# Weights stored in load order, the identity fetched apart from the masks, fewer filler matmuls

**Trace summary.** The page is one execution under the profiler, slowest core; times in us unless marked ns, Lnnn a source line. Parts: engine busy times, 40 slices in busy tenths (PEclk is TensorE's granted clock), DMA queues, the critical chain, the costliest instruction groups (busy, mean ns, idle before and its releaser), DMA issues.

```text
span 2536.0 us, 35279 instructions
## 1 busy us (share of the span) xinstructions
PE 1792.4 (71%) x13132; PEld 854.1 (34%) x13132; DVE 1641.0 (65%) x3836; ACT 970.4 (38%) x2654; POOL 972.5 (38%) x896
## 2 busy tenths in 40 slices
PE   7997979897876869556765566766986655555554
PEld 5876666543542215112221122221643311111111
DVE  1534457768998666577766776764377666766665
ACT  2411147535344333335533453453334433433333
POOL 3014123334334434444444444442033444454442
PEclk9999989999998869677887787887998877687777
DMA  8269769999999999999999999998369999999997
GB/s 316 100 246 335 266 247 370 387 394 403 363 370 419 417 416 376 418 421 414 421 417 421 418 418 419 416 388 353 129 267 420 420 421 421 417 413 421 418 414 292
DMA packets 182700, 938.58 MB, mean 370 GB/s; under 512 B 18160, under 2 KB 35440, under 8 KB 83200
## 3 DMA queue, kind: packets, MB, share of 16 engines
q0 software_dynamic: 114912, 808.16, 77.9%
q1 hardware_dynamic: 67616, 128.15, 13.9%
HBM read 935.10 MB, written 1.15 MB: 369 GB/s over the span
## 4 chain that ended last, share of the span: by engine, by line
DMA 41%; PE 32%; DVE 11%; issue 6%; ACT 5%; POOL 5%; DVEq 0%; POOLq 0%; SPq 0%; ACTq 0%
DMA arena<-in_experts,expert_cur 37%; PE ps L2026 11%; PE ps L1225 11%; DVE arena L2108 5%; POOL arena L1932 4%; DMA wring<-in_ev_w_in 3%; ACT diag L1952 2%; PE ps L1237 2%; PE ps L1772 2%; ACT coef L1948 1%; PE ps L1250 1%; PE ps L1450 1%; PE ps L1810 1%; ACT acts L1947 1%; DVE straight L1986 1%
## 5 line engine op out<-in xcount | busy, mean ns | idle before, releaser
L2026 PE MATMUL ps<-arena,diag 64*64 64x512 f32 x6144 | 988.9, 772 | 632.3 <-ACT diag L1952 628.5
L1932 POOL DMA_INDIRECT arena<-in_experts,expert_cur x768 | 903.7, 1177 | 1299.0 <-PE ps L2026 992.6
L2108 DVE CUSTOM_DVE_ANT_0 arena<-arena 128x1024 f32<-128x1024 f32 x768 | 943.1, 1229 | 573.6 <-DMA arena<-in_experts,expert_cur 561.6
L2026 PEld LDWEIGHTS ps<-arena,diag 64*64 64x64 f32 x6144 | 242.2, 160 | 1280.7 <-ACT diag L1952 926.2
L1947 ACT ACTIVATE acts<-dots 128x2 f32<-128x2 f32 x384 | 78.1, 203 | 1028.7 <-DVE dots L2108 1020.2
L1952 ACT ACTIVATE diag<-consts,coef 128x128 f32<-128x128 f32 x768 | 266.1, 393 | 12.5
L1948 ACT ACTIVATE coef<-acts,gate_cur 128x1 f32<-128x1 f32 x768 | 184.8, 288 | 12.6
L1225 PE MATMUL ps<-wring 128*128 128x256 f32 (+2 forms) x568 | 149.8, 417 | 11.8 <-DMA wring<-in_ev_w_in 11.1
L1225 PEld LDWEIGHTS ps<-wring 128*128 128x128 f32 x568 | 102.9, 200 | 75.1 <-issue 58.7
L1225 PE MATMUL ps<-arena,wring 128*128 128x256 f32 (+1 forms) x576 | 117.1, 363 | 6.4 <-issue 5.6
L1225 PEld LDWEIGHTS ps<-arena,wring 128*128 128x128 f32 x576 | 101.1, 200 | 24.3 <-issue 12.4
(11 more groups left out here) (378 smaller groups left out, 1828.3 us busy)
## 6 DMA issues: line engine op xcount, KB each, us to landing
wring<-in_w_mod SPq DMA_DIRECT2D x18, 2048.0 KB, 9.5
wring<-in_ev_w_in SPq DMA_DIRECT2D x14, 1024.0 KB, 40.2
arena<-in_w_mod SPq DMA_DIRECT2D x6, 2048.0 KB, 10.4
wring<-in_ev_w_in SPq DMA_DIRECT2D x6, 2048.0 KB, 12.6
arena<-in_experts,expert_cur POOLq DMA_INDIRECT x768
wring<-in_p_w_q SPq DMA_DIRECT2D x5, 2048.0 KB, 22.4
wring<-in_ev_w_out SPq DMA_DIRECT2D x3, 2048.0 KB, 50.4
wring<-in_od_w_out SPq DMA_DIRECT2D x2, 2048.0 KB, 9.3
```

The lines of the kernel that those rows point to most:

```text
L1932: nc.gpsimd.indirect_dma_start(ring[:, k % RING, :], None, table, bass.IndirectOffsetOnAxis(ap=expert_cur[:, par, k:k + 1], axis=0),).then ...
L2026: last = nc.tensor.matmul(ps[rows_of(o), sum_bank(G // PH, i, c), :], diag[rows_of(i), slot, rows_of(i)], ring[rows_of(i), slot, D + 512 * ...
L2108: ins = nc.vector.tensor_tensor_reduce(out=ring[:, slot, 0:D], in0=ring[:, slot, 0:D], in1=place, scale=1.0, scalar=0.0, op0=ALU.mult, op1 ...
```

**Starting point.**

| what | value |
|---|---|
| time, median of 3 runs | 2543.5 us |
| profiled execution, time / span | 2537.83 / 2536.0 us |
| busy: PE / DVE / ACT / POOL | 71% / 65% / 38% / 38% |
| HBM read | 935.10 MB, 369 GB/s over the span |
| software queue (gathers) | 114912 packets, 808.16 MB |
| hardware queue (weights and others) | 67616 packets, 128.15 MB |
| chain that ended last | DMA 41%, PE 32%, DVE 11% |

**Reference program.**

```python
for i in range(2):
    mod_x = split(silu(c) @ w_mod[i] + b_mod[i], 6); mod_c = ...   # c_ctx
    hx = modulate(rms_norm(x, norm1[i]), mod_x[0], mod_x[1]); hc = ...
    if i == 0:                      # proj = h @ w_in; conv; gdn; @ w_out
        yc, s_f, s_b = even_mixer(hc, ev_w_in, ..., ev_w_out, zero, zero)
        yx, _, _ = even_mixer(hx, ev_w_in, ..., ev_w_out, s_f, s_b)
    else:
        yx = attention(hx, hc, od_w_in, w_uq, w_ukv) @ od_w_out
    x = x + mod_x[2] * yx
    hx2 = modulate(rms_norm(x, norm2[i]), mod_x[3], mod_x[4])
    x = x + mod_x[5] * peer(hx2, p_w_q[i], p_keys[i], p_u[i], p_v[i])
    # the same for ctx in the first layer
return rms_norm(x, norm_f)

# peer: 8 heads, 16 of 16,384 experts for each head and token
act = gelu(einsum('td,thkd->thk', h, u_tab[idx]))
out = einsum('thk,thkd->td', gate * act, v_tab[idx])
```

**Change tried.** The host stores each weight in the order in which it is loaded, so that a load reads one contiguous run of each partition. The identity (64 KB) is fetched alone by GpSimd's queue; the masks follow behind the first chunk of `w_in` on SyncE's queue, and the tokens of x behind the fourth. TensorE waits for the identity alone, and for the masks at the first product that reads one. The filler matmuls go from 4, 4, 4, 4, 4 to 3, 3, 3, 1, 3.

```diff
-            k, n = src.shape[1], src.shape[2]
-            dst = weight_slot(slot)[:, 0:k * n].rearrange("p (k n) -> p k n", k=k)
-            sp.dma_start(dst, src).then_inc(w_landed[slot], 16)
+            sp.dma_start(weight_slot(slot), src).then_inc(w_landed[slot], 16)
...
-                src = ktiles(T["ev_w_in"], 512 * c + 256 * half, 512 * c + 256 * half + 256)
-                dst = half_slot(i).rearrange("p (k n) -> p k n", k=KT)
-            sp.dma_start(dst, src).then_inc(half_landed[i % 4], 16)
+            src = T["ev_w_in"][c][:, 2048 * half:2048 * half + 2048]
+            sp.dma_start(half_slot(i), src).then_inc(half_landed[i % 4], 16)
...
+                    if s == 0:
+                        pe.wait_ge(masks_landed, 16)
...
-                sp.dma_start(w_ab, ktiles(T["ev_w_in"], 3584, 3600)).then_inc(w_ab_landed, 16)
-                sp.wait_ge(x_landed, 16)
-                sp.dma_start(x[:, 2:4, :], T["x"].rearrange("(t p) d -> p t d", p=P)).then_inc(x_landed, 16)
-                for c in W_IN_ORDER:
-                    load_weight(sp, ("w_in", c), ktiles(T["ev_w_in"], c * 512, (c + 1) * 512))
+                sp.dma_start(small[:, 672:800], T["w_ab"]).then_inc(w_ab_landed, 16)
+                for i, c in enumerate(W_IN_ORDER):
+                    load_weight(sp, ("w_in", c), T["ev_w_in"][c])
+                    if i == 0:
+                        sp.dma_start(consts[:, P:], T["consts"][:, P:]).then_inc(masks_landed, 16)
+                    if i == 3:
+                        sp.wait_ge(x_landed, 16)
+                        sp.dma_start(x[:, 2:4, :], T["x"].rearrange("(t p) d -> p t d", p=P)).then_inc(x_landed, 16)
...
-                pool.dma_start(consts[:, :], T["consts"]).then_inc(consts_landed, 16)
+                pool.dma_start(const(IDENT), T["consts"][:, 0:P]).then_inc(ident_landed, 16)
...
-                pe.wait_ge(consts_landed, 6 * 16)
+                pe.wait_ge(ident_landed, 16)
                 for t in range(2):
                     norm_pe(pe, "m0", t, hbuf0[0][:, t, :])
                 for n in range(1, N_COLUMNS):
-                    keep_busy(5, 4)
+                    keep_busy(5, 3)
                     mod_pe(pe, n)
                     column_pe(pe, n - 1)
-                keep_busy(5, 4)
+                keep_busy(5, 1)
                 column_pe(pe, N_COLUMNS - 1)
-                keep_busy(5, 4)
+                keep_busy(5, 3)
...
-                load_late(sp, "kv1", w_kv1, ktiles(T["od_w_in"], QL, QL + KVL + ROPE))
+                load_late(sp, "kv1", w_kv1, T["w_kv1"])
```

More of the change, by code:

```diff
@@ L557, in build @@
         consts_landed = sem("consts_landed")
+        ident_landed = sem("identity_landed")
+        masks_landed = sem("masks_landed")
         c_landed = sem("c_landed")
@@ L739, in w_in_block @@
             if s == 0:
-                w = weights(eng, ("w_in", c)).rearrange("p (k n) -> p k n", k=KT)
-                return w[:, :, b * P:(b + 1) * P]
-            w = half_weights(eng, c, b // 2).rearrange("p (k n) -> p k n", k=KT)
+                w = weights(eng, ("w_in", c))[:, 2048 * (b // 2):2048 * (b // 2) + 2048]
+            else:
+                w = half_weights(eng, c, b // 2)
+            w = w.rearrange("p (k n) -> p k n", k=KT)
             return w[:, :, (b % 2) * P:(b % 2 + 1) * P]
-        def ktiles(w, lo, hi):
-            return w.rearrange("(k p) n -> p k n", p=P)[:, :, lo:hi]
         def heads(ap):
@@ L895, in mixer_dma @@
             for c in range(2):
-                load_weight(sp, ("w_out0", s, c), ktiles(T["ev_w_out"], c * 512, (c + 1) * 512))
+                load_weight(sp, ("w_out0", s, c), T["ev_w_out"][c])
             wait_stored(sp, 5)
@@ L904, in mixer_dma @@
             for c in range(2):
-                load_weight(sp, ("w_q0", s, c), ktiles(T["p_w_q"][0], c * 512, (c + 1) * 512))
+                load_weight(sp, ("w_q0", s, c), T["w_q0"][c])
             if s == 1:
@@ L1816, in load_mod @@
                     i, c = MODS[n]
-                    load_weight(sp, ("mod", i, c), ktiles(T["w_mod"][i], c * 512, (c + 1) * 512))
+                    load_weight(sp, ("mod", i, c), T["w_mod"][i, c])
                 sp.dma_start(sTin, T["c_cols"]).then_inc(c_landed, 16)
@@ L1867, in _ @@
                     modulated_act(act, 0, t)
-                act.wait_ge(consts_landed, 6 * 16)
+                act.wait_ge(consts_landed, 5 * 16)
                 whole(qkv_act(act, 0))
@@ L1881, in _ @@
                     modulated_dve(dve, 0, t)
-                dve.wait_ge(consts_landed, 6 * 16)
+                dve.wait_ge(consts_landed, 5 * 16)
+                dve.wait_ge(masks_landed, 16)
                 whole(qkv_dve(dve, 0))
@@ L2199, in load_late @@
         def load_late(sp, name, dst, src):
-            sp.dma_start(dst.rearrange("p (k n) -> p k n", k=src.shape[1]), src).then_inc(late_landed[name], 16)
+            sp.dma_start(dst, src).then_inc(late_landed[name], 16)
         def late_weights(pe, name, where, k):
@@ L2564, in _ @@
                 peer_gate_dma(sp)
-                load_late(sp, "kv1", w_kv1, ktiles(T["od_w_in"], QL, QL + KVL + ROPE))
-                load_late(sp, "ukv", w_ukv, ktiles(T["ukv"], 0, HC * (NOPE + VD)))
+                load_late(sp, "kv1", w_kv1, T["w_kv1"])
+                load_late(sp, "ukv", w_ukv, T["ukv"])
                 sp.dma_start(lat_gain[:, 0:QL], T["q_norm"].partition_broadcast(P)).then_inc(bc_landed["lat",], 16)
@@ L2574, in _ @@
                 sp.wait_ge(product.sem, product.count(("ckvT", 1)))
-                load_late(sp, "q_1", w_q_1, ktiles(T["od_w_in"], 0, QL))
+                load_late(sp, "q_1", w_q_1, T["w_q_1"])
                 sp.wait_ge(product.sem, product.count(("v", 2, 1)))
-                load_late(sp, "uq_r", w_uq_r, ktiles(T["uq_rope"], 0, HC * ROPE))
-                load_late(sp, "uq_n", w_uq_n, ktiles(T["uq_nope"], 0, HC * NOPE))
+                load_late(sp, "uq_r", w_uq_r, T["uq_rope"])
+                load_late(sp, "uq_n", w_uq_n, T["uq_nope"])
             @block.gpsimd
@@ L2622, in _ @@
                 tile_summed(sp, NTOK - 1)
-                load_late(sp, "ukv_3", w_ukv_3, ktiles(T["ukv"], 0, HC * (NOPE + VD)))
-                load_late(sp, "uq_n3", w_uq_n3, ktiles(T["uq_nope"], 0, HC * NOPE))
-                load_late(sp, "uq_r3", w_uq_r3, ktiles(T["uq_rope"], 0, HC * ROPE))
+                load_late(sp, "ukv_3", w_ukv_3, T["ukv"])
+                load_late(sp, "uq_n3", w_uq_n3, T["uq_nope"])
+                load_late(sp, "uq_r3", w_uq_r3, T["uq_rope"])
                 sp.wait_ge(product.sem, product.count(("lkv", 3)))
-                load_late(sp, "out1_0", w_out1[0], ktiles(T["od_w_out"], 0, 512))
+                load_late(sp, "out1_0", w_out1[0], T["od_w_out"][0])
                 sp.wait_ge(product.sem, product.count(("lq", 3)))
-                load_late(sp, "out1_1", w_out1[1], ktiles(T["od_w_out"], 512, 1024))
-                load_late(sp, "q1_0", w_q1[0], ktiles(T["p_w_q"][1], 0, 256))
+                load_late(sp, "out1_1", w_out1[1], T["od_w_out"][1])
+                load_late(sp, "q1_0", w_q1[0], T["w_q1_0"])
                 sp.wait_ge(product.sem, product.count(("st", 1)))
@@ L3038, in _ @@
                 sp.wait_ge(product.sem, product.count(("sc", UNITS - 1)))
-                load_late(sp, "q1_1", w_q1[1], ktiles(T["p_w_q"][1], 256, 512))
+                load_late(sp, "q1_1", w_q1[1], T["w_q1_1"])
                 sp.wait_ge(product.sem, product.count(("out1", 3, 0)))
-                load_late(sp, "q1_2", w_q1[2], ktiles(T["p_w_q"][1], 512, 1024))
+                load_late(sp, "q1_2", w_q1[2], T["w_q1_2"])
                 sp.wait_ge(product.sem, product.count(("out1", 3, 1)))
@@ L3080, with by_rows, by_columns @@
     a = {k: np.asarray(v) for k, v in inputs.items()}
+    def by_rows(w):
+        return w.reshape(-1, P, w.shape[1]).transpose(1, 0, 2).reshape(P, -1)
+    def by_columns(w, n=512):
+        return np.stack([by_rows(w[:, c:c + n]) for c in range(0, w.shape[1], n)])
+    w_in = a["ev_w_in"][0]
+    w_in_chunks = np.stack([by_rows(w_in[:, 3072:3584]) if c == 6 else
+                            np.concatenate([by_rows(w_in[:, 512 * c + lo:512 * c + lo + 256]) for lo in (0, 256)], 1)
+                            for c in range(7)])
+    w_in_odd, w_q1 = a["od_w_in"][0], a["p_w_q"][1]
     consts, iota, rope = constants()
@@ L3090 @@
         "c_cols": np.stack([a["c_ctx"].reshape(KT, P), a["c"][0].reshape(KT, P)], 2).transpose(1, 0, 2).reshape(P, 2 * KT),
-        "w_mod": a["w_mod"], "b_mod": a["b_mod"].reshape(2, 6, D),
+        "w_mod": np.stack([by_columns(w) for w in a["w_mod"]]), "b_mod": a["b_mod"].reshape(2, 6, D),
         "norms": np.stack([a["norm1"], a["norm2"]], 1),
-        "ev_w_in": a["ev_w_in"][0],
+        "ev_w_in": w_in_chunks, "w_ab": by_rows(w_in[:, 3584:]),
         "conv_w": np.concatenate([a["ev_a_conv"][0], a["ev_qkv_conv"][0]], 1).reshape(3, 16, P).transpose(2, 1, 0),
```

(11 more changed lines are left out.)

**Outcome.** New time over old: 0.9894, so faster.

The changed kernel takes 2517.6 us (median of four runs, 2509.28 to 2522.06) beside 2539.13 us for the kernel before: a ratio of 0.9894 with a 95% interval of 0.9866 to 0.9921.

What follows compares the result with a forecast made beforehand. TensorE was taken to bound the kernel until the first expert gathers, DMA bytes per second from about 380 us. Start 12, middle 11 and later layer 1 sum to 24 us saved: 2519 us, 8 times in 10 between 2498 and 2537.

Steps and rivals of the forecast that it cites:

- the middle term: Stages with weights loading beside gathers: half of a 5.5% lower DMA rate, over 420 us, gives back about 11 us.
- The start: Up to the first input product: fewer fillers, earlier weights and a dropped wait save 12 us, all on the path.
- Seven fillers: Before the first input product: seven of twenty filler matmuls removed, at 0.86 us each, save 6.0 us.
- The wait for the last small constant: At the start: TensorE's wait for that constant, 1.2 us by the trace, goes.
- The terms for earlier weights: At the start: constants leaving the queue ahead of modulation weights save some 2.5 us; wider rows may bring 2 us.
- Earlier landing itself is worth little: Middle: TensorE waited only 11.1 us for these input weights, and bytes that come first push gathers back.
- The later layer: Weight loads of the later layer may give 1 us.
- The clock as the way to a slower kernel: First stage: uncovered weight waits lower TensorE's clock; five groups cost 34 us, ending near 2554 us; slower by over 0.5%: 0.04.

**Why the prediction was right, and where its sum was not.**

It forecast 2519 us, 24 us less than before; measured were 2517.6 us, 21.5 us less by the medians (ratio 0.9894, interval 0.9866 to 0.9921). That the totals agree so closely is in part luck: the terms below, read from one profiled execution of each kernel, add up to 15.8 us, and the middle term came near its size for another reason than the one given.

**The main cause** is the layout, together with one wait that the layout would otherwise have made expensive. The layout with TensorE waiting for the constants' matrices alone took 2522.17 us beside 2545.3 (ratio 0.9911), close to the whole change. The layout alone took 2541.53 us beside 2546.55 (0.9979), since its first input product came at 60.08 us for 44.89; the rest of the change with row-major weights took 2541.09 us beside 2546.55 (0.9971). Added up the two parts give 0.5%; together they give 1.06%. With the layout and that one wait made shorter the first expert gather was issued 7.8 us earlier, and from there to the last gather of the first layer it took 11.3 us less (1394.3 for 1405.7 us), as TensorE no longer waits 11.1 us there for weights that land late.

**The start, forecast at 12 us, gave 8.5** at the first input product (36.43 for 44.89 us) and 6.6 at the first gather (333.87 for 340.51 us). Two other kernels with this start issued the first gather at 333.10 and 330.23 us, so the gain there is 6.6 to 10.3 us. Two terms were mis-sized:
- *Seven fillers at 0.86 us, 6.0 us, "all on the path".* With the twenty fillers put back into the changed kernel the first product came 4.55 us later, not 6.0, as without the seven TensorE waits 1.1 us for a weight chunk and for ScalarE. The first gather was then issued at 333.68 us, for 330.23 to 333.87 with thirteen. Part of the gain goes at the first input products, 96 records that took 17.54 us with twenty fillers put back and 20.98 after the change, where the granted clock was 0.50, the 1.2 GHz level, for 5.9 us. But they took 19.3 us in the two other kernels with this start, and 19.23 us in the kernel before, whose granted clock was 0.69 over 5.4 us there with all twenty fillers. So how much of the 4.55 us is paid back, and whether fewer fillers are the cause, stays open; by the first gather the seven fillers are worth between nothing and 3.5 us, and the whole time (ratio 0.9905 with twenty, 0.9894 with thirteen) does not resolve it.
- *The wait for the last small constant, 1.2 us.* That was its price beside row-major weights. Beside wide rows the constant landed 20.4 us after its issue for 7.5, and TensorE waited 14.9 us for it. Dropping the wait is worth 17.2 us at the first product with the new layout. The term was read from a profile in which the other half of the change was not yet made.

The terms for earlier weights, 2.5 us for the constants out of the way and perhaps 2 for wider rows, gave 2.9 together: the first modulation product began at 11.73 for 14.66 us. With row-major weights and the constants out of the way it began at 12.34 us, so the first term was right and wider rows added 0.6.

**The middle, forecast at 11 us, gave 8.5** in the pair of profiles, measured from the first to the last gather that is issued in the first layer (the gather stage). Over all kernels that had no late halves of `w_in` put in on purpose, the stage took 1405.7 and 1409.8 us with row-major weights, and 1393.4, 1394.3, 1397.2 and 1398.0 us with weights in load order, 12.0 us between the means. The size was right, the reason was not. The prediction took half of a 5.5% lower rate over 420 us. Some of that is there: at a full DMA share the rate was 409 GB/s with short rows and 421 with wide ones, 2.9%, but only over the some 112 us in which such halves loaded (404 to 476 and 500 to 540 us), which makes 3.2 us. Most of the 5.5% was not the rows' doing: over 536 to 802 us the rate was 386 GB/s before, and over the same work after the change (528 to 791 us) 388. The Trainium skill, "DMA: Bandwidth & Descriptors", section "Specifications", has transfers at line rate from 512 bytes. By that, rows of 1 KB would cost nothing; beside gathers the total was 2.9% lower with them, and the measurement decides.

The step that failed is *"Earlier landing itself is worth little"*, argued from TensorE's 11.1 us of waits and from full DMA engines. The times at which GpSimd issued the gathers show it. How many us later than in the changed kernel a gather was issued, counted from each kernel's first:

| kernel | 40th | 50th | 60th | 70th | 512th, the last |
|---|---|---|---|---|---|
| before | -4.6 | 1.9 | 2.1 | 8.1 | 8.5 |
| row-major weights, the rest changed | -4.6 | 1.5 | 1.6 | 12.3 | 12.6 |
| changed, x mixer's halves in short rows | -4.5 | 8.3 | 10.0 | 19.8 | 16.4 |
| changed, wide halves held up | 7.5 | 22.3 | 34.3 | 64.8 | 60.4 |

While short rows load, the gathers are ahead at first, as the weights get less of the engines: 4.6 us at the 40th. Then each wait of TensorE costs. The kernel before lost 6.5 us between the 40th and the 50th gather, around its wait of 5.32 us, and 6.0 us between the 60th and the 70th, around its wait of 5.75 us. In the other three kernels, too, the gathers fell back by 1.0 to 1.3 times every wait of 4.8 us or more. Behind the 70th gather, some 220 of 1400 us into the stage, where other weights load in short rows as well, the kernel before lost only 0.4 us more. (The other three kernels with all weights in load order stay within 2 us of the changed one up to the 70th gather.) So the stage was gained at the two waits, less that head start, and not by bytes per second over 420 us.

That waits cost without short rows is shown by the wide rows that were held up: TensorE waited 58.1 us and the gather stage grew by 60.4 us, with 120 packets more in the hardware queue. With only the 1 MB half loads of the x mixer back in short rows it waited 22.7 us, and the stage grew by 16.4 us. The mechanism shows in that run: while TensorE waits it sums no experts, the ring of eight slots does not come free, no gather is issued for 16.42 us, and behind the wait the DMA moves 201 to 209 GB/s for 16 us. The engines were full during the wait and a good half busy after it (a share of 0.61 to 0.62). What short rows would cost if nobody waited, no run measured; the windows put it at 3.2 us.

**Why the halves came so late** in short rows: 40.2 us in the median for 1 MB, 9.6 us in wide ones, beside the same gathers of 8 KB rows. An estimate: if the engines took one row of each queue in turn, a half in rows of 1 KB would get a ninth of 421 GB/s and take 22 us, or 45 us behind another half (they are often issued in pairs); in rows of 8 KB it would get one half and take 5 or 10 us. Measured were 22.8 to 44.4 us, and 4.9 to 15.0. The Trainium skill, "DMA: Bandwidth & Descriptors", section "Queues, rings and completion order", has each DMA engine take turns between its queues a whole packet at a time. By that rule, worked out with each row as a packet, a queue's share follows the size of its rows, and the traces agree for the weights (40.2 to 9.6 us beside gathers). The small constants, which landed in 20.4 us for 7.5 beside wide weights, fit it too; but there the weights were also queued sooner (three loads issued in 1.62 us for 9.08), and no run parts the two.

**The later layer, forecast at 1 us**, gave 0.7 us by the two profiles. That is not resolved: from the last gather of the first layer to the end it took 789.8 and 790.4 us with row-major weights and 789.2 to 795.2 us in the other kernels.

**The clock as the way to a slower kernel**, five groups of 32 matmuls at half clock for 34 us, rested on a misread row: the group that took 13.74 us ran at a granted clock of 1.00 on matmuls of 512 columns, and those that took 6.9 us have 256. The granted clock did fall at the first products, for 5.9 us and not through the stage; those records took 20.98 us, with 19.23 in the kernel before.

**What to carry to other kernels.**

Store a weight in the order in which it is loaded when it loads beside gathers or other wide transfers: the gain is less in the bytes per second than in the weight's share of the engines, and so in when it lands. Then look for what loses that share: small transfers of another queue will land late, and each wait on them has to be moved to the first reader. A wait of the engine that frees a ring's slots costs after it ends (here 1.0 to 1.3 us of gathers for each us of a longer wait), so full DMA engines during the wait do not show that it is hidden.

**What the runs showed that was not expected.**

- Beside wide weight rows a constant on another queue landed 20.4 us after its issue for 7.5, and the layout alone moved the first product from 44.89 to 60.08 us.
- Short rows also hold up the issuing queue: SyncE needed 9.08 us to issue the first three modulation loads before, and 1.77 us after.
- In one pair, taking seven fillers away gained 4.55 us at the first product and nothing at the first gather. The granted clock was 0.50 for 5.9 us a few microseconds later; it also fell there in the kernel before, with all its fillers and TensorE busy without a gap.
